# The squares of the differential heads move from GpSimd to VectorE, with an accumulator

**Profile.** One profiled execution on the slowest core, in us unless ns is written; L12 is line 12 of the kernel. 1 busy time (PEld: TensorE's weight loads), 2 busy tenths in 40 slices (PEclk: granted clock), 3 DMA queues, 4 the chain that ended last, 5 costly groups with the idle time before them and its releaser, 6 DMA issues.

```text
span 1110.6 us, 19111 instructions; the slowest of 8 cores (1104.8 to 1110.6 us)
## 1 busy us (share of the span) xinstructions
PE 1030.1 (93%) x6704; PEld 519.9 (47%) x6704; DVE 559.3 (50%) x896; ACT 483.2 (44%) x613; POOL 270.5 (24%) x264
## 2 busy tenths in 40 slices
PE   4899999999988677899998999999999999999995
PEld 1344455655865344444444444444444444444442
DVE  3364345444566765567574464333333333335788
ACT  2233465665667688355376758200320031013344
POOL 3254203012131200046358766700000000000002
PEclk9999999999989677899999999999999999999998
DMA  9903402020856720300004202222140314020122
GB/s 147 212 20 66 87 1 39 1 40 1 134 96 134 178 71 2 114 1 1 1 1 76 39 14 64 36 41 47 30 76 1 50 28 76 1 38 1 76 114 114
DMA packets 16108, 63.07 MB, mean 57 GB/s; under 512 B 2320, under 2 KB 3600, under 8 KB 11920
## 3 DMA queue, kind: packets, MB, share of 16 engines
q0 software_dynamic: 7056, 38.28, 20.5%
q1 hardware_dynamic: 8960, 23.56, 6.1%
HBM read 89.62 MB, written 8.39 MB: 88 GB/s over the span
## 4 chain that ended last, share of the span: by engine, by line
PE 80%; DVE 7%; issue 5%; ACT 4%; DMA 2%; POOL 1%; DVEq 0%; ACTq 0%; POOLq 0%
PE psall L739 62%; PE psall L848 5%; PE psall L957 3%; PE psall L819 3%; PE psall L827 2%; PE psall L860 2%; PE psall L764 2%; DMA arena<-xt 2%; DVE psall L1280 1%; PE psall L925 1%; ACT arena L1040 1%; DVE arena L1190 1%; ACT arena L1070 1%; ACT arena L1045 1%; PE psall L745 1%
## 5 line engine op out<-in xcount | busy, mean ns | idle before, releaser
L739 PE MATMUL psall<-arena 128*128 128x512 bf16 (+1 forms) x3488 | 756.9, 375 | 8.6 <-DVE arena L1264 3.8
L739 PEld LDWEIGHTS psall<-arena 128*128 128x128 bf16 x3488 | 338.7, 98 | 393.7 <-issue 20.0
L1103 ACT ACTIVATE arena<-psall 128x1024 f32<-128x1024 f32 x64 | 65.2, 1024 | 306.3 <-PE psall L739 305.8
L1040 ACT ACTIVATE arena<-psall 128x1024 bf16<-128x1024 f32 (+1 forms) x144 | 132.7, 978 | 53.1 <-PE psall L819 52.8
L1359 DVE TENSOR_TENSOR arena<-arena,psall 128x1024 bf16<-128x1024 f32 x64 | 77.9, 1221 | 133.5 <-ACT arena L1103 133.5
L651 POOL TENSOR_TENSOR arena<-arena 128x1024 f32<-128x1024 f32 x32 | 75.4, 2356 | 92.8 <-ACT arena L1075 92.8
L645 POOL DMA_DIRECT2D arena<-wp x29 | 16.2, 559 | 308.9 <-PE psall L739 299.0
L1045 ACT ACTIVATE arena<-psall 128x1024 bf16<-128x1024 f32 (+1 forms) x72 | 70.3, 1001 | 22.6 <-DVE psall L1280 22.2
L848 PE MATMUL psall<-arena 128*128 128x129 bf16 x1088 | 77.9, 223 | 1.8 <-DVE arena L1190 1.5
L653 POOL TENSOR_TENSOR arena<-arena 128x1024 f32<-128x1024 f32 x32 | 75.3, 2353 | 4.6
L848 PEld LDWEIGHTS psall<-arena 128*128 128x128 bf16 x1088 | 65.2, 99 | 19.4 <-issue 15.0
(11 more groups left out here) (116 smaller groups left out, 810.8 us busy)
## 6 DMA issues: line engine op xcount, KB each, us to landing
arena<-wp POOLq DMA_DIRECT2D x30, 1024.0 KB, 9.7
arena<-x SPq DMA_DIRECT2D x4, 2048.0 KB, 10.0
out<-arena SPq DMA_DIRECT2D x15, 512.0 KB, 2.7
arena<-lnp SPq DMA_DIRECT2D x3, 1024.0 KB, 8.4
arena<-wp POOLq DMA_DIRECT2D x8, 256.0 KB, 17.7
arena<-xt POOLq DMA_DIRECT2D x8, 256.0 KB, 21.7
arena<-xt POOLq DMA_DIRECT2D x2, 1024.0 KB, 45.6
arena<-arena SPq DMA_DIRECT2D x32, 64.0 KB, 10.0
```

The costliest lines, as they stand in the source:

```text
L739: i = e.matmul(out, lhs, rhs, start=n == 0, stop=n == len(pairs) - 1)
L1040: empties(e.activation(p[:, :, 0:w], pspair(b)[:, :, 0:w], AF.Exp, scale=0.125), it)
L1103: e.activation(rl[n % 2].rearrange("p (t n) -> p t n", t=2), pspair(b), AF.Relu).then_inc(s_relu, 1)
```

**Starting point.**

| | us |
|---|---|
| median of 3 runs | 1111.06 (1109.87 to 1111.87) |
| the profiled execution | 1112.17 |
| its span, slowest core (core 5) | 1110.6 |
| TensorE (PE) busy | 1030.1 (93%) |
| VectorE (DVE) busy | 559.3 (50%) |
| ScalarE (ACT) busy | 483.2 (44%) |
| GpSimd (POOL) busy | 270.5 (24%) |

**Task.**

```python
def rms_norm(x, g):
    xf = x.astype(jnp.float32)
    y = xf * lax.rsqrt(jnp.mean(jnp.square(xf), axis=-1, keepdims=True) + LN_EPS)
    return (y * g.astype(jnp.float32)).astype(x.dtype)

def diff_attention(q, k, v, lam_vecs, lambda_init, subln_g):
    ...
        p = jax.nn.softmax(jnp.where(allowed, s, NEG_INF), axis=-1)
        a = p[:, 0] - lam * p[:, 1]
        return jnp.einsum('bhqk,bkhe->bqhe', a.astype(v.dtype), v)
    ...
    return rms_norm(o, subln_g) * (1.0 - lambda_init)
```

**Change tried.** VectorE squares and sums each head as it is combined, by one operation with an accumulator for each half of the queries (128 values in, a square out that nobody reads, and one sum). GpSimd's squares and VectorE's separate sums are dropped, with their semaphore. The steps "rs", "nm" and "dt" of the long group are put ahead of those of the short one, and some come a unit or more sooner.

```diff
-                apart = (1, 2, 2, 3, 4, 6, 7) if g != DIFF_SEQ[-1] else (1, 3, 4, 6, 9, 11, 12)
-                for n, unit in zip(apart, (("sq", long), ("sq", g), ("rs", long, g), ("nm", long), ("nm", g), ("dt", long),
-                                           ("dt", g))):
-                    later.setdefault(m + n, []).append(unit)
+                apart = (2, 2, 3, 4, 5, 7) if g != DIFF_SEQ[-1] else (3, 3, 4, 5, 8, 11)
+                for n, unit in zip(apart, (("rs", long), ("nm", long), ("rs", g), ("nm", g), ("dt", long), ("dt", g))):
+                    later.setdefault(m + n - 1, []).append(unit)
...
-                elif k == "sq":
-                    g = it[1]
-                    n = DIFF_SEQ.index(g)
-                    e.wait_ge(s_yb, combined["do", g, 3])
-                    if done_masks[0]:
-                        e.wait_ge(s_msk, done_masks[0])
-                    for q in range(2):
-                        yf = yb[g % 2][:, q, :, :].rearrange("p h e -> p (h e)")
-                        if n:
-                            e.wait_ge(s_ss, 2 * n - 1 + q)
-                        e.tensor_tensor(ysq[:, 512 * q:512 * q + 512], yf, yf, ALU.mult).then_inc(s_ysq, 1)
-                    done_squares[0] += 2
...
                 i.then_inc(s_yb, 1)
+                e.wait_ge(s_yb, combined["do", g, h])
+                if summed[0]:
+                    e.wait_ge(s_ss, summed[0])
+                for q in range(2):
+                    i = e.scalar_tensor_tensor(ysq[q], y[:, q, h, :], 1.0, y[:, q, h, :], ALU.mult, ALU.mult,
+                                               accum_out=ssd[g % 2][:, 4 * q + h:4 * q + h + 1])
+                    if q == 0 or h < 3:
+                        step(i)
+                    else:
+                        i.then_inc(s_ss, 1)
+                        summed[0] += 1
...
-                elif k == "sq":
-                    g = it[1]
-                    n = DIFF_SEQ.index(g)
-                    if n >= 2:
-                        e.wait_ge(s_rs, n - 1)
-                    for q in range(2):
-                        e.wait_ge(s_ysq, 2 * n + q + 1)
-                        e.reduce_sum(ssd[g % 2][:, 4 * q:4 * q + 4], ysq[:, 512 * q:512 * q + 512].rearrange(
-                            "p (x e) -> p x e", x=4), mybir.AxisListType.X).then_inc(s_ss, 1)
```

More of the change, by code:

```diff
@@ L438, in build_program @@
         yb = [f32(1024).rearrange("p (q h e) -> p q h e", q=2, h=4) for _ in range(2)]
-        ysq = f32(1024)
+        top[0] += 4096
         y16 = [bf16(1024).rearrange("p (q h e) -> p q h e", q=2, h=4) for _ in range(2)]
@@ L465, in build_program @@
         osum = f32(516).rearrange("p (t n) -> p t n", t=2)
+        ysq = [f32(128) for _ in range(2)]
         at(m_sp + 12288)
@@ L515, in build_program @@
         s_msk = sem("diff_masked")
-        s_ysq = sem("diff_squares")
         s_yb = sem("diff_heads")
@@ L632, in _ @@
         def _(e):
-            done_masks, done_squares, done_norms = [0], [0], [0]
+            done_masks, done_norms = [0], [0]
             order = [0]
@@ L682, in _ @@
                     done_masks[0] += len(masks(m))
-                    if done_squares[0]:
-                        e.wait_ge(s_ysq, done_squares[0])
                     if done_norms[0]:
@@ L1051, in _ @@
                     for g in it[1:]:
-                        e.wait_ge(s_ss, 2 * DIFF_SEQ.index(g) + 2)
+                        e.wait_ge(s_ss, DIFF_SEQ.index(g) + 1)
                         step(e.activation(rsd[g % 2], ssd[g % 2], AF.Ln, scale=1.0 / 128.0, bias=epsc))
@@ L1179, in angles @@
                 e.wait_ge(s_tab, 1)
+            summed = [0]
             def diff_combine(g, h):
```

**After the run.** Change in run time: +0.29%.

The changed kernel takes 1.0029 times as long as the kernel before (95% interval 1.0021 to 1.0037), that is 1114.3 us against 1111.07. It became slower by 3.2 us. The profiled execution took 1113.17 us, its span on the slowest core (now core 7) is 1111.6 us. Of the 11 executions of each kernel one ran in a slow state (1207.56 us before, 1255.06 us after) and is left out of the ratio.

A forecast was written before the change was run, and what follows sets the result against it. TensorE was taken to bound the differential stage, other engines counting only where it waits. Gains of 2.7 + 1.3 + 1 less 2 us of loss gave 3 us gained: 1108.0 us, range 1103.0 to 1113.0.

The forecast's parts named there:

- TensorE bounds this stage: Differential stage: TensorE nearly always busy (1030.1 of 1110.6 us overall), so VectorE's and GpSimd's work counts only where TensorE waits.
- The gain: Savings where separate sums and waits for GpSimd's squares go: 2.7 + 1.3 + 1 us.
- an earlier cast: After the first pair's last head, the cast freeing TensorE's banks starts about 2.7 us earlier without separate sums and their wait.
- the clock: Stretch with the stall, slowest core: granted clock 0.73 cost perhaps 1 to 2 us; shorter idle may save it, 1.3 summed.
- the passage to the chunked heads: Two 1.27 us sums delay a bias add, TensorE waits 1.23 us; four sums leave, squares come instead: 1 us net gain.
- the long stop: TensorE's 3.18 us wait before 313.89 us, placed after the last head of the first pair of query groups.
- The price of the squares: VectorE: 64 added 128x128 operations at 349 ns, 22 us, about 0.7 us a head; mostly fitting into idle time.
- The loss: First pair's four heads, short closing behind long, can each lose 0.7 us; some cast waits grow: 2 us in all.
- The strongest counter-case: Each of 32 heads delays a copy or cast, 0.35 us visible: 11 us loss against 5 gained, 1117 us; held unlikely.

**Why the prediction was wrong.**

Forecast were 1108.0 us, 3 us faster, with 1113.0 us as the upper end of the range; measured were 1114.3 us, 3.2 us slower. The main cause is VectorE's 64 squares, which stand in its order directly ahead of copies and casts that TensorE waits for: with the squares alone left out and the sums set to a constant, the kernel took 0.9945 times the time of before, 9.3 us less than the changed kernel. The change takes away work that cost about 5 to 6 us, and adds work that costs 6.4 us (measured in the old order of the steps) to 9.3 us (in the new).

- **TensorE bounds this stage, and other engines count only where it waits: right.** VectorE is busy 51% of the span, and still the addition costs time, through about ten waits.
- **The gain, forecast as 5 us: right in size by luck, not in its terms.** It was added up from 2.7 us for an earlier cast, 1.3 us for the clock and 1 us at the passage to the chunked heads. With no squares anywhere, the kernel was 6.1 us faster than before, and 5.0 us with the old order. The prediction put the long stop behind the last head of the first pair; it stands behind the third. In the changed kernel the stop of 3.18 us ahead of TensorE's 313.89 us, where VectorE waited for GpSimd's squares, is gone, and the stretch from the 24th copy to the 25th takes 8.7 us instead of 10.4: 1.7 us of the 2.7 forecast, since the transposes, placed sooner, now wait 1.22 us for GpSimd's scalings. With the old order it takes 7.7 us, all of the 2.7. Not counted was the end of the first pair, 11.9 us instead of 13.7; its 1.8 us stand in for what the other terms lacked. The passage to the chunked heads gave 1.2 us, where 1 was forecast.
- **The clock, forecast as 1.3 us gained: right as to the stretch, wrong in size.** The granted clock at 310 to 316 us was 0.73 on the slowest core and is 1.00 after; but three other cores had 1.00 there before already, and they were only 0.3 us faster (10.3 against 10.6 us from the 24th to the 25th copy) and no faster in the last pair (43.3 us). TensorE at full clock there met a wait of 1.72 us for a cast, where the slowest core waited 0.33 us. After the change the lower clock moved into the last pair, where it costs more: with the squares left out, cores with 0.96 took 44.5 us for it and cores with 1.00 took 42.9, and in the changed kernel all eight cores were at 0.93 to 0.97. The prediction had no term for this. How much of the squares' cost goes through the clock no run shows apart; the two groups of cores differ by 1.6 us.
- **The price of the squares, 0.7 us a head: right.** A square took 291 ns and a head's chain grew by 0.57 us, with the wait ahead by 0.7 to 0.85 us where a cast stands behind it.
- **The loss, forecast as 2 us: this step failed.** The prediction let most of the added work fit into VectorE's idle time, and counted as visible the first pair's four copies, 0.7 us each, and "some waits for casts", in all 2 us. Four times 0.7 us is 2.8 us already. The part of the copies held: these waits grew by 2.4 us against the same kernel without squares, and the first pair by 2.5 us against before. The waits for casts were more than that. In the last pair TensorE's waits for casts were 2.42, 1.36, 1.68 and 1.81 us, and 1.72, 0.65, 0.83 and 1.10 us with the squares left out: 3.0 us of growth in all. The pair takes 47.3 us instead of 43.3 before, or 42.9 without squares; the lower clock is a part of that. The third pair, with one more wait of 0.66 us for a copy and one of 0.68 us for the emptying of the transposes, takes 50.3 us instead of 48.8 without squares. The passage to the chunked heads takes 26.3 us instead of 24.7. In the last pair casts that free the two banks of the fills stand behind a head, and the kernel before already waited 0.65, 0.83 and 1.10 us for three of them, which said that they had no slack: what was added ahead of them came through whole.
- **The strongest counter-case, 0.35 us a head and 11 us of loss: nearer than the forecast.** Measured were 9.3 us, or 0.29 us a head. The prediction set it aside because the waits were few; but about ten waits that each grow by 0.4 to 0.85 us are enough.
- **The order of the dependent steps, not in the sum.** Put back alone, the old order made the changed kernel 1.8 us faster (1.0013 against 1.0029 times before), but with the squares out it was 1.1 us slower. In the traces the stretch from the first copy into the chunked heads differs by only 0.5 us with the squares, the other way. So the order has a part of at most about 2 us, and where, stays open. Open also is a part of the time itself: in the traces the median core ends 1.9 us later than before (1110.3 against 1108.4 us), and the measured time, that of the slowest core, is 3.2 us longer. Over the executions the slowest core lies on average 3.1 us above the median one in the changed kernel and 2.2 us in the kernel before, so a part of the 3.2 us is spread between cores; its cause stays open too.

Place and amount were told apart too. With all 64 squares kept, but those of the long group's heads put behind the short head's combination, the first pair fell from 49.8 to 47.6 us, where the kernel before has 47.3. The same VectorE work then cost 0.3 us in that pair instead of 2.5; the gain was mostly lost again through later scalings and longer waits for casts, and the kernel was 1.0020 times the kernel before.

**What to carry to other kernels.**

An engine that works in order has a queue, and a busy share of 50% is no slack: look for each operation behind the addition that another engine waits for, and where such a wait exists already, count the addition whole. Work done once at the end of a stage costs once; the same work spread over every head costs at each head that is followed by something urgent. When a long wait is removed by new work on the same engine, sum both over all places of the stage, the small waits of before included. A lower granted clock is priced by other cores of the same execution that kept theirs: here it was worth 0.3 us where TensorE had a wait to absorb it, and 1.6 us where it had not.

**What the runs showed of the hardware.**

An operation of VectorE with an accumulator appears as two instructions, a main one of 291 ns and a read of 81 ns that lies under the next one's time. The Trainium skill, "VectorE: DVE Perf Modes", section "Two Vector instructions with no wait between them", says that such an operation is two instructions, the main one and a read of the accumulator; the trace agrees, with 64 of each.

Once, at the end of the first pair, the same square took up to 1117 ns, beside GpSimd's scaling, which started at 190.91 us. VectorE's timeline of the changed kernel, core 7:

```profile
191.39 0.87 DVE L1195 SCALAR_TENSOR_TENSOR arena<-arena 128x128 f32<-128x128 f32 x1 [0.18 <-DVE arena L1186]
...
192.19 1.12 DVE L1195 SCALAR_TENSOR_TENSOR arena<-arena 128x128 f32<-128x128 f32 x1
```

and GpSimd's, the same core:

```profile
190.91 2.25 POOL L700 TENSOR_TENSOR arena<-arena 128x512 bf16<-128x512 f32 x2 [4.23 <-ACT arena L1040]
```

So here the two slow each other: the squares were three to four times as long as their median, and the two scalings took 2.25 us against 2.04 us of the next two. It cost no time: the stretch from the 8th to the 9th copy takes 11.9 us with the squares and without them. The separate sums of the kernel before, with one input, lay between 672 and 686 ns throughout, though GpSimd's squares ran beside some of them. The Trainium skill, "SBUF — State Buffer", section "Who interferes with whom", states that a VectorE instruction with two inputs in SBUF contends with a GpSimd instruction that reads SBUF, and that on this chip tensor_reduce never contends. The trace agrees on the first with the 870 and 1117 ns of the squares, whose two inputs both lie in SBUF, and on the second with the 672 to 686 ns of the sums.

In the kernel before, GpSimd's squares slowed VectorE too, in the combination of the last heads of a pair. Core 5:

```profile
307.42 1.06 DVE L1194 TENSOR_SCALAR arena<-arena 128x2 f32<-128x2 f32 x1
```

This small operation takes 229 ns at the median of its 32 instances; three, which ran beside GpSimd's squares, took 825 to 1065 ns. In the changed kernel, where GpSimd squares nothing, its 32 instances take 228 to 230 ns.
